# Eight buffers instead of four for the samples' cached value pages

### What does this kernel compute?

```python
def _sb_attention(q, k, v, q_pos, k_pos):
    ...
        z = jnp.einsum('bqhd,bkhd->bhqk', qi, k).astype(jnp.float32) * d ** -0.5
        mask = k_pos[None, :] < pi[:, None]
        lm = jnp.where(mask, jax.nn.log_sigmoid(-z), 0.0)
        la = jax.nn.log_sigmoid(z) + lax.cumsum(lm, axis=3, reverse=True) - lm
        a = jnp.where(mask, jnp.exp(la), 0.0)
        return jnp.einsum('bhqk,bkhd->bqhd', a.astype(v.dtype), v)
...
def _layer0(x, pos, s0, sb_past, norm_g, w_in, ret_gn_g, sb_qn_g, sb_kn_g, w_out):
    z = _rmsnorm(x, norm_g) @ w_in
    rq, rk, rv, rg, sq, sk, sv, sg = jnp.split(z, 8, axis=-1)
    ...
    o_ret, s_new = _retention(rq, rk, rv.reshape(b, l, H_RET, HEAD_DIM), s0)
    ...
    k_all = jnp.concatenate([sb_past[0].astype(sk.dtype), sk], axis=1)
    v_all = jnp.concatenate([sb_past[1].astype(sv.dtype), sv], axis=1)
    ...
    o_sb = _sb_attention(sq, k_all, v_all, pos, k_pos).reshape(b, l, SB_WIDTH)
    mix = jnp.concatenate([o_ret * jax.nn.silu(rg), o_sb * jax.nn.silu(sg)], axis=-1)
    return x + mix @ w_out, s_new.astype(s0.dtype), sk, sv
```

### What does the change do?

The value pages get eight places: the four of before, and four in `A_rs`, the 2048 columns where the retention state lies until it has been stored. Page j lies in place j mod 8. The first use of the upper four places waits until VectorE has read `A_rs` (`rs_t`) and both halves of the state have landed in `o3` (`rows_moved` at 48). The four semaphores that counted the loading of the input tiles count the upper places too, which is why they start from 16 there. The key pages go on through four places.

```diff
+NVRING = 8
...
-        vpage_loaded = [sem(f"vpage_loaded{i}") for i in range(4)]
+        vpage_loaded = [sem(f"vpage_loaded{i}") for i in range(4)] + s_x[0:4]
+        vpage_base = [0] * 4 + [16] * 4
...
+        vpages = [pages[:, u:u + 1, :] for u in range(4)] + [A_rs[:, u * HW:(u + 1) * HW].rearrange("p (a c) -> p a c", a=1) for u in range(4)]
...
+        def page_names(eng, col):
+            return [eng.value_load(table[0:1, bass.ds(col + u, 1)], min_val=0, max_val=cache_k.shape[0] - 1) for u in range(4)]
+        def load_page(eng, cache, name, dst, loaded):
+            eng.dma_start(dst, cache[bass.ds(name, 1)].rearrange("n p c -> p n c")).then_inc(loaded, 16)
...
-                load_pages(sp, "cache_sb_v", vpage_loaded, NB * NPG, 0, 1)
+                names = page_names(sp, 0)
+                for u in range(4):
+                    sp.wait_ge(page_free, NB * NPG + u + 1)
+                    load_page(sp, cache_v, names[u], vpages[u], vpage_loaded[u])
...
                 sp.wait_ge(rs_S, 1)
                 for u in range(2):
-                    store(outs["o3"].rearrange("b (a u) d e -> u d b a e", u=2)[u], by_pair(A_rs)[halves(u)])
-
-                load_pages(sp, "cache_sb_v", vpage_loaded, NB * NPG, 1, NB * NPG // 4)
+                    sp.dma_start(outs["o3"].rearrange("b (a u) d e -> u d b a e", u=2)[u], by_pair(A_rs)[halves(u)]).then_inc(rows_moved, 16)
+                names = page_names(sp, 4)
+                sp.wait_ge(rs_t, 1)
+                sp.wait_ge(rows_moved, 48)
+                for u in range(4):
+                    load_page(sp, cache_v, names[u], vpages[4 + u], vpage_loaded[4 + u])
+                with sp.Fori(1, NB * NPG // NVRING) as r:
+                    for w in range(0, NVRING, 4):
+                        names = page_names(sp, r * NVRING + w)
+                        for u in range(w, w + 4):
+                            sp.wait_ge(page_free, r * NVRING + (4 + NB * NPG - NVRING + u + 1))
+                            load_page(sp, cache_v, names[u - w], vpages[u], vpage_loaded[u])
...
-                        pe.wait_ge(vpage_loaded[j % 4], 16 * (j // 4 + 1))
+                        pe.wait_ge(vpage_loaded[j % NVRING], vpage_base[j % NVRING] + 16 * (j // NVRING + 1))
                         row = j % 4 * 32
-                        pe.matmul(ps[row:row + H, 7, :], zs[:, j * H:(j + 1) * H], pages[:, j % 4, :],
+                        pe.matmul(ps[row:row + H, 7, :], zs[:, j * H:(j + 1) * H], vpages[j % NVRING][:, 0],
```

More of the change, by code:

```diff
@@ L210, in build @@
         s_first, s_aux, s_table, w_first = sem("first_loaded"), sem("aux_loaded"), sem("table_loaded"), sem("w_first_loaded")
-        s_x = [sem(f"x_loaded{t}") for t in range(NT + 1)]
+        s_x = [sem(f"x_or_page_loaded{t}") for t in range(NT)] + [sem("x_rows_loaded")]
         w_loaded = [sem("w_loaded0"), sem("w_loaded1")]
         page_loaded = [sem(f"page_loaded{i}") for i in range(4)]
-        vpage_loaded = [sem(f"vpage_loaded{i}") for i in range(4)]
+        vpage_loaded = [sem(f"vpage_loaded{i}") for i in range(4)] + s_x[0:4]
+        vpage_base = [0] * 4 + [16] * 4
         page_free = sem("page_free")
@@ L230, in build @@
             sem("rs_" + x) for x in ("in", "turned", "S", "t", "sum", "row", "sent", "back", "done"))
-        rv_sent = sem("rv_sent")
+        rows_moved = sem("rows_moved")
         zeroed, zeroed_stats, rstd_x = sem("zeroed"), sem("zeroed_stats"), sem("rstd_x")
@@ L351, in by_pair @@
             return a.rearrange("p (b a e) -> p b a e", b=NB, a=NHP)
[L353 to L362, removed]
+        vpages = [pages[:, u:u + 1, :] for u in range(4)] + [A_rs[:, u * HW:(u + 1) * HW].rearrange("p (a c) -> p a c", a=1) for u in range(4)]
+        cache_k, cache_v = (ins[name].rearrange("n p h d -> n p (h d)") for name in ("cache_sb_k", "cache_sb_v"))
+        def page_names(eng, col):
+            return [eng.value_load(table[0:1, bass.ds(col + u, 1)], min_val=0, max_val=cache_k.shape[0] - 1) for u in range(4)]
+        def load_page(eng, cache, name, dst, loaded):
+            eng.dma_start(dst, cache[bass.ds(name, 1)].rearrange("n p c -> p n c")).then_inc(loaded, 16)
         with nc.Block() as block:
@@ L494, in _ @@
                     sp.dma_start(by_pair(A_rs)[halves(u)], ins["state_ret"].rearrange("b (a u) d e -> u d b a e", u=2)[u]).then_inc(rs_in, 16)
-                load_pages(sp, "cache_sb_v", vpage_loaded, NB * NPG, 0, 1)
+                names = page_names(sp, 0)
+                for u in range(4):
+                    sp.wait_ge(page_free, NB * NPG + u + 1)
+                    load_page(sp, cache_v, names[u], vpages[u], vpage_loaded[u])
                 sp.wait_ge(bank_free, 5 + 5 * 7)
-                sp.dma_start(d_rv, sec(NT, RV)).then_inc(rv_sent, 16)
-                sp.wait_ge(rv_sent, 16)
+                sp.dma_start(d_rv, sec(NT, RV)).then_inc(rows_moved, 16)
+                sp.wait_ge(rows_moved, 16)
                 for u in range(2):
@@ L600, in _ @@
                 pool.sem_inc(page_free, 4)
-                load_pages(pool, "cache_sb_k", page_loaded, 0, 0, NB * NPG // 4)
+                with pool.Fori(0, NB * NPG // 4) as r:
+                    names = page_names(pool, r * 4)
+                    for u in range(4):
+                        pool.wait_ge(page_free, r * 4 + (u + 1))
+                        load_page(pool, cache_k, names[u], pages[:, u:u + 1, :], page_loaded[u])
                 st = Steps(pool, pool_step)
```

### What did one profiled run look like?

The page is one execution under the profiler, slowest core; times in us unless marked ns, Lnnn a source line. Parts: engine busy times, 40 slices in busy tenths (PEclk is TensorE's granted clock), DMA queues, the critical chain, the costliest instruction groups (busy, mean ns, idle before and its releaser), DMA issues.

```text
span 954.9 us, 15899 instructions
## 1 busy us (share of the span) xinstructions
PE 910.5 (95%) x5224; PEld 484.9 (51%) x5224; DVE 485.2 (51%) x965; ACT 292.8 (31%) x716; POOL 249.2 (26%) x353
## 2 busy tenths in 40 slices
PE   8999999999899999999999999999799998888998
PEld 4444444444455543544565676567454444444444
DVE  1148778779445553121224262723677776688311
ACT  6111111113354442032101010423655565655000
POOL 0000223200023340240424242000433446366000
PEclk9999999999899999999999999999799998999999
DMA  9333666593144547782324142130121225032211
GB/s 346 112 130 115 229 230 182 194 294 81 45 134 139 171 154 277 273 209 97 94 84 141 37 138 74 35 91 1 44 68 51 61 74 170 1 89 80 91 45 45
DMA packets 82487, 117.61 MB, mean 123 GB/s; under 512 B 21006, under 2 KB 45790, under 8 KB 82094
## 3 DMA queue, kind: packets, MB, share of 16 engines
q1 hardware_dynamic: 61824, 78.87, 25.1%
q0 software_dynamic: 10944, 29.41, 10.3%
q10 hardware_dynamic: 9648, 8.41, 2.6%
HBM read 108.70 MB, written 11.36 MB: 126 GB/s over the span
## 4 chain that ended last, share of the span: by engine, by line
PE 83%; DVE 5%; DMA 3%; issue 3%; ACT 2%; SPq 1%; POOL 1%; POOLq 1%; ACTq 0%; DVEq 0%
PE ps L732 26%; PE ps L992 11%; PE ps L998 6%; PE ps L1296 6%; PE ps L1015 4%; PE ps L741 4%; PE ps L1054 3%; PE ps L930 3%; PE ps L1166 3%; PE ps L1177 2%; DMA arena<-cache_sb_v 2%; PE ps L908 2%; DVE work L2005 2%; PE ps L880 2%; PE ps L1032 1%
## 5 line engine op out<-in xcount | busy, mean ns | idle before, releaser
L732 PE MATMUL ps<-wring,arena 128*128 128x512 f32 x448 | 195.3, 594 | 1.5 <-issue 1.5
L732 PEld LDWEIGHTS ps<-wring,arena 128*128 128x128 f32 x448 | 84.1, 190 | 104.0 <-issue 103.9
L671 POOL TENSOR_TENSOR z<-z,work 128x1024 f32<-128x1024 f32 (+1 forms) x64 | 80.1, 1254 | 156.3 <-DVE work L2013 155.6
L992 PE MATMUL ps<-wring,z 128*128 128x512 f32 (+2 forms) x320 | 107.1, 490 | 0.0
L1528 ACT ACTIVATE z<-ps,work 128x512 f32<-128x512 f32 (+3 forms) x128 | 66.3, 524 | 73.1 <-DVE work L2005 70.2
L1351 ACT ACTIVATE z<-ps 128x512 f32<-128x512 f32 (+1 forms) x64 | 27.4, 433 | 181.8 <-PE ps L732 147.6
L992 PEld LDWEIGHTS ps<-wring,z 128*128 128x128 f32 x320 | 55.3, 192 | 43.4 <-issue 41.8
L361 POOL DMA_DIRECT2D arena<-cache_sb_k x64 | 34.4, 537 | 161.6 <-DVE work L1648 137.7
L1853 DVE TENSOR_TENSOR arena<-ps,consts 128x512 f32<-128x512 f32 x32 | 30.3, 1020 | 82.3 <-PE ps L1032 82.3
L1810 DVE TENSOR_TENSOR xres<-xres,ps 128x512 f32<-128x512 f32 (+1 forms) x32 | 15.5, 484 | 86.4 <-PE ps L1296 38.9
L2005 DVE TENSOR_REDUCE work<-ps 128x1 f32<-128x512 f32 (+3 forms) x128 | 56.9, 486 | 2.2
(11 more groups left out here) (325 smaller groups left out, 1279.6 us busy)
## 6 DMA issues: line engine op xcount, KB each, us to landing
wring<-w_in SPq DMA_DIRECT2D x12, 2048.0 KB, 10.7
arena<-cache_sb_k POOLq DMA_DIRECT2D x64, 256.0 KB, 3.0
arena<-cache_sb_v SPq DMA_DIRECT2D x64, 256.0 KB, 3.4
wring<-w_out SPq DMA_DIRECT2D x3, 2048.0 KB, 8.0
arena<-cache_sel_k SPq DMA_DIRECT2D x64, 64.0 KB, 1.8
consts<-aux SPq DMA_DIRECT2D x1, 2315.5 KB, 15.8
xres<-x_prompt SPq DMA_DIRECT2D x4, 512.0 KB, 9.4
wring<-w_in SPq DMA_DIRECT2D x2, 1024.0 KB, 8.5
```

The lines of the kernel that those rows point to most:

```text
L671: nc.gpsimd.tensor_tensor(P_u(n), P_u(n), bc(coef(n).unsqueeze(2), [P, 2, (NT - n % NT) * P]), ALU.mult).then_inc(n_scaled, 1)
L732: mm = pe.matmul(ps[:, t, 0:width], stat, mov, start=(k == 0), stop=(k == KT - 1))
L992: mm = pe.matmul(ps[:, bank, at:at + w], normed1(k, t), wring[:, slot, k, lo:lo + w], start=(k == 0), stop=(k == KT - 1))
```

### What were the times without the change?

| what | value |
|---|---|
| time, median of 3 runs | 960.65 us (955.3 to 961.91) |
| span of the profiled execution | 954.9 us (no separate time is listed for it) |
| TensorE matmul busy | 910.5 us, 95% |
| VectorE busy | 485.2 us, 51% |
| ScalarE busy | 292.8 us, 31% |
| GpSimd busy | 249.2 us, 26% |
| chain that ended last | TensorE 83%, VectorE 5%, DMA 3%, the sync engine's queue 1% |
| of that chain, transfers of value pages | 2% |
| value pages: issue to landing, median | 3.4 us (2.5 to 7.3) |

### Did it help?

Run time went down by 1.4%.

The kernel after takes 945.41 us (median of 4 runs, 943.65 to 947.74) against 959.07 us (median of 4 runs, 955.3 to 961.91) for the kernel before: a ratio of 0.9857, with a 95% interval of 0.9825 to 0.989. That is 13.7 us less, with an interval of 10.5 to 16.8 us. The profiled execution took 944.18 us, and its span is 942.5 us (954.9 before).

The account below looks back on a forecast made before the run. The prediction took TensorE to set the pace in the attention's 16 steps, held up by late value pages: 960.65 us less 16.3 us of waits, plus 2 us left in the last four steps, gives about 946.4 us, range 941 to 954.

Parts of the forecast that it names:

- The cause: In the samples' value-page sums: pages requested only when their buffer comes free land late, idling TensorE 16.3 us in 25 waits.
- The size: Whole kernel: 960.65 - 16.3 + 2 gives about 946.4 us, range 941 to 954; faster by over 1% with 0.75.
- The first term: At the value-page matmuls in the attention's 16 steps: TensorE's 16.3 us of page waits, all taken off the time.
- all of the waits lay on the path: Attention stage: all 16.3 us count, since TensorE goes straight on with its own work into the output projection.
- 2 us for waits that stay: Last four steps: they are short and transfers already run at 258 GB/s, so about 2 us of waiting is left.
- strongest way to fail: Attention scores: TensorE waits for ScalarE and VectorE instead of pages; with late second four pages, about 961 us.
- The start of the second four pages: After the state's store: transfers stand at 1 GB/s from 250 to 262 us, so these pages land before they are needed.
- The last steps: Last four of the attention's 16 steps: short, transfers already at 258 GB/s; about 2 us of waiting stays there.

### Why was the prediction right?

- **The cause.** The prediction held that value pages were late because a page could be asked for only when its own place, one of four, had just come free, and that eight places remove this. That is what happened: TensorE's waits for pages fell from 16.3 to 2.2 us, and the kernel from 959.07 to 945.41 us (ratio 0.9857, 0.9825 to 0.989). The lead alone does it: with the eight places kept but each page asked for four pages ahead, as before, the waits were 16.8 us and the kernel took 957.0 us (ratio 0.9982, 0.9964 to 1.0001); asked for six pages ahead, 9.6 us and 948.48 us. With the old four places and the reading of page names left out, so that the sync engine had less to do, they were 16.6 us and the kernel took 958.87 us (ratio 1.0004).

- **The size.** The sum was 960.65 - 16.3 + 2 = 946.4 us, a gain of 14.3 us, in a range of 941 to 954 us; measured are 945.41 us and a gain of 13.7 us (10.5 to 16.8). The first term rests on two things that could have failed. One is that all of the waits lay on the path: the stage from the first page to the output projection shrank by 11.2 us, and the part of the program behind it moved forward with it. The other is that the 16.3 us, summed over weight loads and matmuls of one engine, isn't counted twice. By the timeline a step spends 1.04 us on its four pages when they are there, and the nine steps that waited in the kernel before spent 16.0 us more than that (one began its pages at 348.28 us and ended them at 351.56 us, 2.24 us over). With no page loaded after the eighth the stage was 13.2 us shorter than before; without the 0.7 us of its first step, and with 3.1 us of other waits that had come up, that is 15.6 us.

- **What it left out.** The forecast allowed 2 us for waits that stay, and 2.2 us stayed, but it put nothing down for waits that come up in their place. TensorE now waits 3.1 us for ScalarE and VectorE in the attention's own chain, and the same five waits show, to the tenth of a microsecond, when pages after the eighth aren't loaded at all. The prediction named this as its strongest way to fail, at about 961 us; the mechanism exists, but it hides 3.1 us of 16.3, not all. By the waits alone the gain of the stage would have been 16.3 - 2.2 - 3.1 = 11.0 us, and the profile shows 11.2.

- **What was luck.** The medians give 13.7 us, 2.5 us more than the stage, and this made up for most of the 3.1 us that the forecast had left out. Some 0.7 us came ahead of the stage. Much of the rest goes with TensorE's mean granted clock, which differs from execution to execution: 0.98 to 0.988 in 20 executions of the kernel before (median 0.984), 0.985 to 0.989 in the four of the kernel after (median 0.987), and the executions with the higher clock are mostly the shorter ones. Where both kernels have 0.985, the two executions before took 956.43 and 958.22 us and the two after 947.74 and 946.64 us, 10.1 us apart by their means. So at the same clock the change is worth 10 to 11 us, an estimate from these four executions and the stage. Whether the change also raises the clock, or the four executions happened to have a high one, stays open.

- **The start of the second four pages.** The forecast had the store of the state finished by 250 us, so that these pages land before they are needed. They moved between 250 and 262 us, where the transfers now run at 88 GB/s instead of 1, and the second step, which had begun its pages with waits of 0.33, 1.17 and 0.54 us at the weight load, has none.

- **The last steps.** The forecast expected what is left to lie in the last four steps. It lies in the last one alone. There the final page took 8.75 us to land, against a median of 3.6 us; the timeline shows ScalarE's queue asking for 2 MB of output weights at 345.98 us, before the last four pages were asked for from 346.93 us on, and the transfers at 388 GB/s from 350 to 356 us. The last four pages were also asked for late: the matmuls that freed their places ended at 344.93 us, but the sync engine was still issuing the four pages before until 344.08 us and then read names until 346.67 us, and the final page went out at 349.55 us. The weights took 12.7 us and landed at 358.7 us, so a final page on time would have brought the output projection, which starts at 359.36 us, forward by 0.7 us at most unless the weights came sooner too. The Trainium skill's page "DMA: Bandwidth & Descriptors", section "Queues, rings and completion order", says that each of the transfer engines goes round the queues that have work. The trace agrees in so far as the value page, asked for 3.6 us after the weights and on another queue, landed at 358.3 us, 0.4 us before them; no run moved the weights' load or took work from the sync engine in the kernel after, so how much of the 8.75 us and of the late request either costs was not tried.

- **How it could be seen beforehand.** The waits stood at one line, for the same kind of transfer, 25 times in nine of the 16 steps, on the engine that was otherwise busy. The Trainium skill's page "Perfetto Trace Analysis", section "Optimization Strategy", reads a gap that repeats on the engine that should be full as a possible sign of too few buffers. This trace agrees: 16.3 us of such gaps with four places, 2.2 us with eight, and 16.8 us with eight places used like four.

### What carries over to other kernels?

When the busiest engine waits again and again for transfers that are asked for as their buffer comes free, count how long before its use a transfer is asked for, and compare that with the time it takes to land in the shortest steps, not the mean one: here pages asked for six places ahead of their use still left 9.6 us of waits, at short steps of 4 to 5 us that follow each other and beside another large load at the end, and pages asked for eight ahead left 2.2 us. Memory that another tensor gives up in time is a place for such buffers, if its last reader and its store are waited for. Set some of the gain aside for the next wait in line: of 16.3 us, 3.1 came back as waits for other engines.

### What was not expected of the hardware?

TensorE stands idle for some 4 us ahead of this stage in every kernel, and behind that its granted clock falls below full, between its levels of 1.2 and 2.4 GHz: 0.51 to 0.75 from 256 to 262 us. From 262 to 268 us it was still 0.82 in the kernel before (columns: window; length; busy PE, PEld, DVE, ACT, POOL; clock; DMA share; GB/s):

```profile
256.00:262.00 6.00, 4.03 (x17) 2.13 (x18) 2.30 (x5) 4.43 (x10) 0.00 (x0) 0.62 0.00 0
262.00:268.00 6.00, 6.00 (x37) 3.21 (x35) 0.43 (x1) 5.01 (x9) 2.49 (x4) 0.82 0.32 104
```

and in the kernel after

```profile
256.00:262.00 6.00, 4.15 (x20) 2.20 (x20) 2.39 (x5) 5.01 (x10) 0.00 (x0) 0.72 0.01 3
262.00:268.00 6.00, 5.69 (x41) 2.84 (x40) 1.79 (x3) 5.67 (x10) 2.49 (x4) 1.00 0.56 176
```

In the same window, 262 to 268 us, the clock was 0.85 with the eight places but each page asked for four pages ahead, 0.87 with four places and no reading of names, 0.92 with a lead of six pages and 0.97 with no page loaded after the eighth. The three kernels that wait for pages in the second step have the lower numbers. With one trace for each kernel it stays open whether the change speeds the clock's return or whether that scatters; what it is worth is small: the first step took 5.24 us before and 4.57 us after, its four pages 1.69 and 0.98 us of that.

The reading of four page names takes the sync engine about 2.5 us (339.20 to 341.74 us in the kernel after), and issuing four loads 2.2 us more. In the four last steps this work stands in the chain of waits, yet leaving the names out of the kernel before did not shorten it (958.87 us against 958.63): a share of the chain is not a price.
